# New orders in a sparse attention and in six norms, and low parts written by two engines in turn

### What does this kernel compute?

```python
h = rms_norm(x, g) * (1 + scale) + shift      # norms 0 and 1: a shift; norms 2 to 5: none
proj = h @ w_in                               # even mixer: q, k, v, index q and k, index weights, u
q, k = rms_norm(q, q_g), rms_norm(k, k_g)
sel = top_k(masked index scores, 64)          # per query
attn = softmax(q k[sel] / 8) v[sel]           # 8 heads of 64, 2 key heads
mixed_g = window_mean_g(u_g) - u_g            # g = 0..3, windows 2, 4, 8, 16
pooled_g = (mixed_g @ pool_w[g]) * pool_scale[g]
x = x + concat([attn, pooled]) @ w_out        # 8 chunks of 128 rows of w_out
x = x + (silu(h2 @ w1) * (h2 @ w3)) @ w2
```

### Which lines change?

The low part of the two shifted norms is made by GpSimd for units 0 and 2 and by VectorE for units 1 and 3, with four buffers of full activations; in norm 0 GpSimd does this ahead of issuing its loads of vectors and masks. The pooled products go to two places between the projections, with their scaling and banks. The output chunk 4 goes ahead of the first logits, chunk 6 is cut in two around the first transposes, the maxima of pairs 0 and 1 follow each other with a second buffer of logits, and one half of output weights is split earlier. The square sums of tokens' second half move behind the scaling in norms 3 and 5, and one of two weight halves is split behind the addition to `x` in front of norms 3 and 5.

```diff
     add("ev_q1", "v")
+    add("ev_pool0", "a")
     add("ev_k", "v")
+    add("ev_pool1", "a")
     add("ev_v", "a")
-    add("ev_pool", "aa")
...
-        h_full = work[:, 2560:3584].rearrange("p (b n) -> p b n", b=2)
+        h_full = work[:, 1536:3584].rearrange("p (b n) -> p b n", b=4)
...
-        ds_lg = big[:, 4, 0:2 * S3].rearrange("p (e n) -> p e n", e=2)
+        ds_lg = [big[:, 4, c:c + 2 * S3].rearrange("p (e n) -> p e n", e=2) for c in (0, 6 * S3)]
...
# GpSimd
+            def low_activations(j, u, base):
+                if j == 0:
+                    pool.wait_ge(unit_free["v"], u + 1)
+                else:
+                    pool.wait_ge(h_used, u + 1)
+                pair = slice(base + 2 * u, base + 2 * u + 2)
+                pool.tensor_tensor(act_lo[:, pair, :], h_full[:, u, :].rearrange("p (k t) -> p k t", k=2),
+                                   act_hi[:, pair, :].bitcast(F32), ALU.subtract).then_inc(h_lo_pool, 1)
+
+            for u in (0, 2):
+                low_activations(0, u, SELF)
             pool.wait_ge(mod_summed, 8)
...
+            for u in (0, 2):
+                low_activations(1, u, KV)
             pool.wait_ge(x_done, 4)
...
# TensorE, fresh_features
-                        if k % 2 == 0:
-                            pe.wait_ge(lo_sem, count + k // 2 + 1)
+                        if k % 4 == 0 and j < 2:
+                            pe.wait_ge(h_lo_pool, 2 * j + k // 4 + 1)
+                        elif k % 4 == 2 and j < 2:
+                            pe.wait_ge(h_lo, 2 * j + k // 4 + 1)
+                        elif k % 2 == 0:
+                            pe.wait_ge(unit_free["v"], count + k // 2 + 1)
...
# TensorE, sparse attention
             head_square_sums(ones64, 16)
+            pool_products(0)
             bank = open_unit("ev_k")
...
+            pool_products(1)
             bank = open_unit("ev_v")
...
-            pe.wait_ge(pool_w_in, 16)
-            for pair in range(2):
-                bank = open_unit("ev_pool")
...
             def ev_out_chunk(c):
                 if c == 4:
-                    pe.wait_ge(unit_free["a"], before("a", unit[0] - 1))
-                    pe.wait_ge(unit_free["v"], before("v", unit[0] - 1))
+                    wait_read(pe, "ev_v", 0)
+                    wait_read(pe, "ev_q1", 0)
...
+            ev_out_chunk(4)
             ds_logits(0)
-            ev_out_chunk(4)
             ds_logits(1)
             ev_out_chunk(5)
+            pe.wait_ge(st("ev_pooled"), 2)
+            s = next_half("ev_out")
+            out_parts(s, OUT2 + 6, (0, 1), False)
             ds_turn(0)
-            ev_out_chunk(6)
+            used(s, out_parts(s, OUT2 + 6, (2, 3), False))
             ds_pv(0)
...
# ScalarE, norm
                 for t, n in ((0, 0), (0, 1), (1, 0), (1, 1)):
-                    if j < 3 or t + n < 2:
+                    if j < 3 or t == 0 or j == 4 and n == 0:
                         squares(t, n)
...
+                if j in (3, 5):
+                    squares(1, 0)
                 if j >= 3:
                     squares(1, 1)
...
# ScalarE, sparse attention: take_pooled scales a pair, as the removed loop did
             scale_unit(16, HD2)
+            take_pooled(0)
             square_unit("ev_k", 0)
             scale_unit(17, HD2)
+            take_pooled(1)
...
# VectorE, norm with a shift
-                    b = u % 2
+                    b = u
...
                     ins.then_inc(freed, 1)
+                    if u % 2 == 0:
+                        continue
                     dve.wait_ge(freed, u + 1)
...
-                    dve.wait_ge(h_lo, lo_n)
...
# VectorE, sparse attention
-            choose(Q0, P, {1: last_i + 10, 4: last_i + 11},
+            choose(Q0, P, {1: last_i + 10, 4: last_i + 11, 7: last_i + 12},
...
             ds_maxima(0)
+            ds_maxima(1)
             advance(first_out + 2)
             ds_scales(0)
-            ds_maxima(1)
-            advance(first_out + 3)
             ds_scales(1)
...
+            advance(first_half[AT[("w1", 0, 0)]])
+            add_y(2, False)
             advance(first_half[AT[("w1", 0, 0)]] + 1)
-            add_y(2, False)
...
+            advance(first_half[AT[("w1", 1, 0)]])
+            add_y(4, False)
             advance(first_half[AT[("w1", 1, 0)]] + 1)
-            add_y(4, False)
```

More of the change, by code:

```diff
@@ L217, in build @@
         UNIT_BANK[FIRST["k"]], UNIT_BANK[FIRST["od_q0"]] = 6, 4
+        UNIT_BANK[FIRST["ev_pool0"]] = UNIT_BANK[FIRST["ev_pool1"]] = 6
+        UNIT_BANK[FIRST["ev_k"]], UNIT_BANK[FIRST["ev_v"]] = 7, FIRST["ev_pool0"] % 4
         def unit_bank(u):
@@ L251, in build @@
         h_hi, h_lo, h_used = sem("h_hi_written"), sem("h_lo_written"), sem("keys_h_read")
+        h_lo_pool, h_first = sem("h_lo_written_by_pool"), sem("own_h_in_full")
         self_hi, self_lo = sem("self_h_hi_written"), sem("self_h_lo_written")
@@ L682, in _ @@
             for pair in range(2):
-                wait_read(pool, "ev_pool", pair)
+                wait_read(pool, f"ev_pool{pair}", 0)
                 c = slice(OUT2 + 4 + 2 * pair, OUT2 + 6 + 2 * pair)
@@ L749, in fresh_features @@
             def fresh_features(dsts, halves, base, j, one_bank):
[L751 to L754, removed]
+                count, lag = (0, 6) if j < 2 else (before("v", FIRST[f"norm{j}"]) - 1, 2)
                 weights = [(by_k(half_flat(w_hi, s)), by_k(half_flat(w_lo, s))) for s in halves]
@@ L1226, in _, with pool_products @@
             head_square_sums(ones64, 16)
+            def pool_products(pair):
+                if pair == 0:
+                    pe.wait_ge(pool_w_in, 16)
+                bank = open_unit(f"ev_pool{pair}")
+                for j in range(2):
+                    g = 2 * pair + j
+                    pe.wait_ge(st("ev_mixed"), g + 1)
+                    ins = pe.matmul(bank[:, j * T:(j + 1) * T], pool_w[:, g, :], mixed[:, g, :], start=True, stop=True)
+                close_unit(ins, half[0] - 1)
+            pool_products(0)
             bank = open_unit("ev_k")
@@ L1734, in _, with take_pooled @@
                     .then_inc(unit_free["a"], 1)
+            def take_pooled(pair):
+                bank = unit_of(f"ev_pool{pair}", 0)
+                for g in (2 * pair, 2 * pair + 1):
+                    ins = act.activation(pooled[:, g, :], bank[:, (g % 2) * T:(g % 2 + 1) * T], ACT.Copy,
+                                         scale=col["ev_pool_scale_2"][:, g:g + 1])
+                ins.then_inc(unit_free["a"], 1)
             square_unit("ev_q0", 0)
@@ L1746, in _ @@
                 .then_inc(unit_free["a"], 1)
[L1747 to L1752, removed]
             def ds_exps(p):
@@ L1760, in ds_exps @@
                         c = 2 * e + t
-                        ins = act.activation(ds_prob[:, p % 2, e, q], ds_lg[:, e, q], ACT.Exp,
+                        ins = act.activation(ds_prob[:, p % 2, e, q], ds_lg[p % 2][:, e, q], ACT.Exp,
                                              bias=ds_neg[:, p % 2, c:c + 1], accum_out=ds_sum[:, p % 2, c:c + 1])
@@ L1904, in norm @@
                 for u in range(4):
-                    b = u % 2
+                    b = u
                     dve.wait_ge(h_hi, 4 * j + u + 1)
                     bank = unit_bank(FIRST[f"norm{j}"] + u)
-                    lo_n = 4 * j + u + 1
                     if shift is None:
@@ L2288, in ds_maxima @@
                         c = 2 * e + t
-                        ins = dve.tensor_tensor_reduce(out=ds_lg[:, e, q], in0=ds_bank(p, e)[:, q], in1=ev_bias_t[:, q],
+                        ins = dve.tensor_tensor_reduce(out=ds_lg[p % 2][:, e, q], in0=ds_bank(p, e)[:, q],
+                                                       in1=ev_bias_t[:, q],
                                                        scale=1.0, scalar=LOW, op0=ALU.add, op1=ALU.max,
```

### What did one profiled run look like?

How to read it: one execution, slowest core, us unless ns; L and a number is a source line. 1 busy time by engine, 2 the same in 40 slices (tenths; PEclk the granted TensorE clock), 3 DMA queues, 4 the chain that set the end, 5 groups by cost and what they waited for, 6 DMA issues and landing times.

```text
span 1201.0 us, 19144 instructions
## 1 busy us (share of the span) xinstructions
PE 1146.8 (95%) x7377; PEld 1032.3 (86%) x7377; DVE 858.5 (71%) x1384; ACT 658.5 (55%) x1095; POOL 198.0 (16%) x220
## 2 busy tenths in 40 slices
PE   3899998999999999999998999999999999999998
PEld 3798998998899899998897688888888887888887
DVE  6878998888776854666579567777674666777775
ACT  2558623474576454775465574545464556554452
POOL 0220011065132200333115200000000353000000
PEclk9899999999999999999999999999999999999999
DMA  9986779804666765432543436655554333566552
GB/s 326 297 287 193 248 269 305 296 2 144 226 175 203 256 210 175 141 106 86 179 131 117 141 115 202 210 178 176 202 180 143 117 110 126 175 210 211 181 176 99
DMA packets 154282, 219.81 MB, mean 183 GB/s; under 512 B 5900, under 2 KB 114864, under 8 KB 154192
## 3 DMA queue, kind: packets, MB, share of 16 engines
q1 hardware_dynamic: 152880, 216.37, 55.4%
q0 software_dynamic: 1104, 2.16, 0.6%
q10 hardware_dynamic: 208, 0.06, 0.0%
HBM read 217.53 MB, written 1.05 MB: 182 GB/s over the span
## 4 chain that ended last, share of the span: by engine, by line
PE 78%; DVE 10%; DMA 5%; ACT 5%; issue 2%; POOL 0%; POOLq 0%; SPq 0%; ACTq 0%; DVEq 0%
PE ps L793 13%; PE ps L797 7%; PE ps L781 6%; PE ps L785 6%; PE ps L782 6%; PE ps L859 6%; PE ps L860 6%; PE ps L864 5%; DMA raw_weights<-in_a_w_in 4%; DVE w_lo L1887 3%; PE ps L830 2%; PE ps L832 2%; PE ps L838 2%; DVE acc L1975 2%; ACT w_hi L1475 1%
## 5 line engine op out<-in xcount | busy, mean ns | idle before, releaser
L1887 DVE TENSOR_TENSOR w_lo<-raw_weights,w_hi 128x1024 fp32r<-128x1024 f32 x348 | 437.8, 1276 | 172.5 <-ACT w_hi L1475 170.6
L1475 ACT ACTIVATE w_hi<-raw_weights 128x1024 fp32r<-128x1024 f32 x348 | 362.3, 1053 | 239.0 <-DMA raw_weights<-in_a_w_in 87.3
L781 PE MATMUL ps<-act_both,w_hi 128*128 128x256 f32 x960 | 238.0, 286 | 4.6 <-ACT w_hi L1475 4.5
L782 PE MATMUL ps<-act_both,w_hi 128*128 128x256 f32 x960 | 235.2, 283 | 0.0
L781 PEld LDWEIGHTS ps<-act_both,w_hi 128*128 128x128 f32 x960 | 183.1, 191 | 8.4 <-issue 6.8
L782 PEld LDWEIGHTS ps<-act_both,w_hi 128*128 128x128 f32 x960 | 183.3, 191 | 0.9 <-issue 0.5
L793 PE MATMUL ps<-act_both,w_hi 128*128 128x512 f32 x672 | 168.0, 392 | 0.0
L793 PEld LDWEIGHTS ps<-act_both,w_hi 128*128 128x128 f32 x672 | 121.8, 189 | 22.5
L785 PE MATMUL ps<-act_both,w_lo 128*128 128x256 f32 x960 | 134.8, 283 | 0.0
L785 PEld LDWEIGHTS ps<-act_both,w_lo 128*128 128x128 f32 x960 | 123.8, 191 | 0.2 <-DVE w_lo L1887 0.2
L859 PE MATMUL ps<-w_hi,act_both 128*128 128x512 f32 x296 | 117.8, 398 | 3.4 <-POOL act_both L688 3.1
(11 more groups left out here) (304 smaller groups left out, 1689.0 us busy)
## 6 DMA issues: line engine op xcount, KB each, us to landing
raw_weights<-in_ffn_w SPq DMA_DIRECT2D x66, 1024.0 KB, 5.2
raw_weights<-in_a_w_in SPq DMA_DIRECT2D x32, 1024.0 KB, 5.7
raw_weights<-in_mod_w SPq DMA_DIRECT2D x24, 1024.0 KB, 5.6
raw_weights<-in_kv_w SPq DMA_DIRECT2D x16, 1024.0 KB, 5.7
raw_weights<-in_b_w_in SPq DMA_DIRECT2D x16, 1024.0 KB, 5.5
raw_weights<-in_od_w_qkv SPq DMA_DIRECT2D x12, 1024.0 KB, 5.0
raw_weights<-in_kv_mod_w SPq DMA_DIRECT2D x8, 1024.0 KB, 5.2
raw_weights<-in_a_w_out SPq DMA_DIRECT2D x8, 1024.0 KB, 5.1
```

The costliest lines, as they stand in the source:

```text
L781: pe.matmul(dst, wh[:, k, :], act_hi[:, base + k, :], start=(k == 0), stop=False)
L782: pe.matmul(dst, wh[:, k, :], act_lo[:, base + k, :], start=False, stop=False)
L1475: act.activation(half_view(w_hi, s), HALVES[s][2], ACT.Copy).then_inc(hi_done, 1)
L1887: dve.tensor_tensor(half_view(w_lo, s), HALVES[s][2], half_view(w_hi, s).bitcast(F32), ALU.subtract).then_inc(lo_done, 1)
```

### How fast was the old version?

| what | value |
|---|---|
| median of 3 runs (lowest, highest) | 1206.92 us (1205.6, 1207.24) |
| profiled execution, its own time | 1202.86 us |
| profiled execution, its span | 1201.0 us |
| granted TensorE clock over the span | 0.995 |
| busy: PE, DVE, ACT, POOL | 1146.8, 858.5, 658.5, 198.0 us |
| PE busy in 322 to 345 us (norm 1) | 19.78 of 23 us |
| PE busy in 650 to 690 us (sparse attention) | 33.51 of 40 us, clock 0.96 |
| PE busy in 690 to 705 us (norm 3) | 13.23 of 15 us |
| PE busy in 705 to 890 us (feed-forward) | 184.63 of 185 us |

### Faster or slower?

Run time stayed within half a per cent, down by 0.47%.

| what | before | after |
|---|---|---|
| median (lowest to highest), 4 runs each | 1206.55 us (1205.6 to 1207.24) | 1200.58 us (1199.72 to 1201.51) |
| ratio, 95% interval | | 0.9953 [0.994, 0.9965] |
| profiled execution, its own time and span | 1202.86, 1201.0 us | 1201.51, 1199.7 us |
| busy PE, DVE, ACT, POOL | 1146.8, 858.5, 658.5, 198.0 us | 1149.2, 859.9, 657.8, 196.0 us |

The kernel is 6.0 us faster. So the traces are read stretch by stretch, each from one event of TensorE to the next, and not by their spans.

What follows compares the result with a forecast made beforehand. TensorE was taken to bound the kernel, with only its few idle spots to be won: 4.5 + 1.3 + 0.3 + 1.7 + 0.2 = 8 us, so 1199 us, range 1195.5 to 1203.

Steps and rivals of the forecast that it cites:

- The start of the sparse attention: Before the first pooled chunk: waits for keys and chunk go, clock stays up, a gain of 4.5 us.
- The terms given for the 4.5: Start of the sparse attention: 1.5 and 3.1 us of waits, about 1 of clock, less 1 for the values' copy.
- ScalarE's copy of the values: Start of the sparse attention: about 1 us of waiting for this copy was to stay.
- The later attention steps: Sparse attention behind its start: same chains waited for as before, so no gain.
- Norm 1: Waits for VectorE and the next weights' high part shrink, GpSimd's second subtraction perhaps just in time: 1.7 us.
- Norm 3: Last wait, for ScalarE: one square sum leaves its path, addition to x begins one weight split earlier: 1.3 us.
- Norm 5: Same reordering as in norm 3, counted as a gain of 0.3 us.
- Norm 0: First shifted norm: it hides its low parts already, so only 0.2 us.

### Why was the prediction right, and where a step of it missed?

The forecast was 1199 us, a gain of 8 us; the kernel took 1200.58 us, 6.0 us less than the 1206.55 us of before (95% interval of the ratio 0.994 to 0.9965). The total came nearer than the steps did. By the traces the steps add up to 4.8 us: a loss of 2.6 us that the forecast put at nothing, 0.6 and 0.7 us too much for the sparse attention and for norm 1, and 0.2 us for norm 0 that no trace can tell, against 0.8 us too little for norm 5 and 0.1 for norm 3. The 1.2 us between 4.8 and 6.0 lie within the interval, and no step stands for them; that they help the forecast is luck.

**The main cause of the gain** is idle time of TensorE taken out at norms 1, 3 and 5. It is kept since the stretches between are filled by TensorE (184.63 of 185 us busy in the first feed-forward). In the traces the norms give 1.0, 1.4 and 1.1 us, 3.5 us together, and each of the three vanished from its stretch when its part was undone. The sparse attention wins 3.9 us at its start and gives 2.6 us back. With its order put back alone the kernel still took 1201.27 us, 0.9963 [0.9949, 0.9977] of before: most of the gain comes from the norms.

**The start of the sparse attention, 4.5 us forecast: 3.9 us measured there.** (The terms given for the 4.5 add up to 4.6.) The forecast was that the pooled products come early enough for output chunk 4 to fill the wait for the keys, and that the clock then stays up. It held in this trace: the wait of 3.08 us for GpSimd's low part of a pooled chunk went, chunk 4 covers the keys' wait (1.50 us before, 0.16 after), and the clock stayed up. Before, the matmuls of high parts behind the wait ran partly at the lower level (granted clock 0.67 over 661 to 666 us); after, it was 1.00 over 660 to 664 us. The clock was in part luck: behind the same wait, with the same steps up to it, it stayed up in three traces of four, and in the fourth, with only the shifted norms undone, it was 0.62 over 4.5 us and 1.35 us were lost. What remained was 2.00 us of waiting for ScalarE's copy of the values, forecast as 1: ScalarE takes the last key norm's logarithm and exponential (0.69 and 0.63 us) ahead of that copy. Busy time by engine, granted clock, DMA share and GB/s, one row of before and two of after, the second of them behind the new wait told next:

```profile
661.00:666.00 5.00, 4.50 (x16) 3.41 (x18) 3.11 (x9) 1.97 (x9) 3.02 (x3) 0.67 0.57 210
```

```profile
660.00:664.00 4.00, 3.70 (x20) 2.87 (x22) 3.76 (x12) 1.48 (x2) 0.00 (x0) 1.00 0.00 0
...
676.00:681.00 5.00, 4.95 (x16) 3.67 (x18) 2.53 (x9) 1.86 (x8) 0.00 (x1) 0.66 0.88 288
```

**"The later attention steps wait for the same chains as before and should give nothing": this step failed.** They gave 2.6 us back: 3.1 us were lost between the third logits and the second product with values (4.12 us before, 7.23 after), and 0.5 us won behind that. The chain is the same, but it now runs while VectorE makes three low parts of weights in a row, and GpSimd's rounding copy of the first attention output, 0.40 us before, took 1.95 us. TensorE waited 1.80 us for the low part made behind that copy, and behind this wait its granted clock was 0.66 over 5 us. With the same sparse attention and the same wait but the clock up (only the orders of norms 3 and 5 undone) the stretch was 5.72 us, so the clock cost 1.5 of the 3.1 us. With two of the three subtractions put behind the third pair's maxima the copy took 0.40 us, the wait fell to 0.25 us, and the kernel took 1197.17 us (0.9927 [0.9915, 0.9939] of before). Against the 1201.27 us of the kernel with the old sparse order, the new order is worth 4.1 us by the medians when the collision is out of its way, near the 4.5 us of the forecast. With the collision it is worth 0.7 us by the medians and 1.3 us by the traces, which the intervals don't set apart from nothing.

The trace of before had shown the collision: GpSimd's subtraction of 2.12 us, by which the forecast priced GpSimd's work, began in the middle of a VectorE subtraction of weights (658.50 to 660.13 us). After, the same GpSimd subtraction came first and took 1.27 us, and VectorE's took 2.35 us where it mostly takes 1.22. In order: two rows of the timeline of before, then two of after.

```profile
658.50 1.63 DVE L1887 TENSOR_TENSOR w_lo<-raw_weights,w_hi 128x1024 fp32r<-128x1024 f32 x1
...
657.45 1.59 POOL L686 CAST act_both<-big 128x512 fp32r<-128x512 f32 x1 [11.55 <-ACT big L1750]
```

```profile
656.70 1.27 POOL L706 TENSOR_TENSOR act_both<-big,act_both 128x512 fp32r<-128x512 f32 x1
656.70 2.35 DVE L1918 TENSOR_TENSOR w_lo<-raw_weights,w_hi 128x1024 fp32r<-128x1024 f32 x1
```

In the first pair GpSimd's copy, 0.61 us when free, was held up by the VectorE subtraction before the one shown, and then held up that one (1.63 us). The Trainium skill, "SBUF — State Buffer", section "Who interferes with whom", says that a VectorE instruction with two inputs in SBUF contends with a GpSimd instruction that reads SBUF, and that whoever comes first holds the shared ports to its end. One trace agrees, that of the kernel with the subtractions moved: there a subtraction ran from 676.28 to 677.50 us, and the copy of the second attention output, begun at 676.49 us, ended at 677.77 us instead of 676.89. The slow copy of the changed kernel lost more than that: it began at 673.24 us, during the second of the three subtractions, which ended at about 673.7 us, but it ended at 675.19 us, behind the third (674.94 us). Why it was not let in between the two, as the copy in the first pair above was, no run shows.

**Norm 1, 1.7 us forecast: 1.0 measured** (10.22 to 9.23 us). The forecast took out the waits for VectorE's low parts and for the next weights, by giving two of four low parts to GpSimd. GpSimd was not too slow; its subtractions took 1.30 us, not the 2.12 us of a held-up one. TensorE's waits for VectorE's low parts (0.15 and 1.01 us) went. The wait for the next weights' high part stayed, 0.63 before and 0.88 us after, since ScalarE's second set of scaled activations still stands ahead of it; ScalarE reached it 7.9 us after the start of the transposes, 9.0 before, which is about the 1.0 us won. The rest of the 1.7 us was not there. With the shifted norms undone the stretch was 10.22 us again.

**Norm 3, 1.3 us forecast: 1.4 measured**, with the wait for ScalarE down from 1.77 to 0.37 us. A square sum had left its path and the addition to x began sooner, as forecast; the two were not undone one by one. **Norm 5, 0.3 us forecast: 1.1 measured.** Only 0.2 of it is the wait at the norm. The rest lies ahead: one subtraction of weights less in front of the addition to x frees GpSimd, whose own subtraction for the last output chunks went from 1.58 to 0.72 us, and TensorE's wait from 1.84 to 0.98 us. It looks like the same collision, here taken away without having been aimed at. With the orders of norms 3 and 5 undone, GpSimd's 1.58 us and TensorE's 1.84 us were back.

**Norm 0, 0.2 us forecast: not to be told.** The stretch up to norm 1 took between 327.6 and 330.5 us with the new norm 0 and 327.2 and 328.8 us with the old one.

The rows behind norm 5's gain, GpSimd (then VectorE) near 1005 us, first of before:

```profile
1004.33 1.45 POOL L596 CAST act_both<-work 128x256 fp32r<-128x256 f32 x1 [3.31 <-DVE work L2410]
1005.86 1.58 POOL L599 TENSOR_TENSOR act_both<-work,act_both 128x256 fp32r<-128x256 f32 x1
...
1004.30 2.56 DVE L1887 TENSOR_TENSOR w_lo<-raw_weights,w_hi 128x1024 fp32r<-128x1024 f32 x2
```

and after, where only one subtraction of VectorE is left:

```profile
1004.06 1.45 POOL L612 CAST act_both<-work 128x256 fp32r<-128x256 f32 x1 [3.31 <-DVE work L2442]
1005.59 0.72 POOL L615 TENSOR_TENSOR act_both<-work,act_both 128x256 fp32r<-128x256 f32 x1
...
1004.03 1.23 DVE L1918 TENSOR_TENSOR w_lo<-raw_weights,w_hi 128x1024 fp32r<-128x1024 f32 x1
```

### What carries over to other kernels?

When an order changes, price not only what each chain waits for but what will run beside its short steps: a 0.40 us copy of GpSimd on the path became 1.95 us, because VectorE's long subtractions had moved next to it. Put such subtractions where GpSimd has nothing on the path. Where the start of a kernel varies by 3 us from run to run, compare traces stretch by stretch, from event to event; for one and the same code the filled stretch from norm 3 to norm 5 agreed within 0.04 us (311.83 to 311.87 us).

### What did the runs show of the hardware?

The same wait does not always cost the same. Behind a wait of 1.8 us at chunk 0, the first chunk of the attention's output, TensorE's clock fell in two of three traces (7.23 and 7.22 us for the stretch) and stayed up in the third (5.72 us). Behind the wait of 2.0 us for the values' copy it fell in one trace of four (1.35 us lost). Behind the wait of 3.08 us it fell both times it was seen, with 1.1 us lost in one trace and more in the other, where the granted clock was 0.50 over 6 us.

Executions of one kernel can differ by some us, and in part with the granted clock. With the orders of norms 3 and 5 undone, four runs with a mean granted clock of 0.996 or 0.997 took 1199.67 to 1201.2 us, and four with 0.993 took 1202.8 to 1203.93 us. The four runs of the changed kernel do not sort by it (1199.72 us at 0.992, 1201.51 us at 0.994).

The collision works both ways, and whoever comes later pays: beside the 2.35 us above, in norm 1 after VectorE's subtraction of activations began while GpSimd's was running and took 0.98 us, where the same one took 0.69 us before. The profile shows the held-up instruction as busy, so its length is the only sign:

```profile
333.42 1.30 POOL L592 TENSOR_TENSOR act_both<-work,act_both 128x512 fp32r<-128x512 f32 x1 [19.47 <-DVE work L1950]
334.28 0.98 DVE L1957 TENSOR_TENSOR act_both<-work,act_both 128x512 fp32r<-128x512 f32 x1
```
